# Weights and sums of a down stage stored as one run per partition, and four rounds of token sums moved from the down stage into the up stage, in a one-core encoder layer kernel

## The chip, the cores and the metric

The kernel runs on one core of a Trainium2 chip. The metric is the time of one execution on the device, in microseconds (us). The kernel before takes 2443.53 us, the median of three runs (2442.58 to 2444.98).

## The reference

The reference applies one encoder layer to two groups of tokens, x_prompt (256 tokens) and x_sample (1024 tokens), with the same weights. The model width is 1024. The layer ends in a gated feed-forward part, which is where all of the change lies:

```python
def encoder_layer(x, ...):
    h = rmsnorm(x, pre_mix_norm)
    z = h @ w_in + b_in                      # projections for both branches
    ya = windowed_gqa_attention(...)         # 16 heads of 64, window 128
    ym = bidirectional_mlstm(...)            # 4 heads of 256, chunks of 128
    merged = g_att * (ya @ w_att_branch) + g_mlstm * (ym @ w_mlstm_branch)
    x = x + rmsnorm(merged @ w_out, post_mix_norm)
    h2 = rmsnorm(x, pre_ffn_norm)
    a, gate = jnp.split(h2 @ w_ffn_up, 2, axis=-1)          # 1024 -> 2 * 2816
    a = centred_depthwise_conv(a, ffn_conv_w, ffn_conv_b)   # width 3
    f = jax.nn.gelu(a, approximate=True) * gate
    x = x + rmsnorm(f @ w_ffn_down, post_ffn_norm)          # 2816 -> 1024
    return x
```

## The kernel before, in words

All 1280 tokens are columns, and the features are the 128 partitions of a tile. Every product is computed three times over with operands split into a high and a low part (`x_hi*w_hi + x_lo*w_hi + x_hi*w_lo`), so each weight tile that arrives by DMA as `raw` is first copied by ScalarE into a rounded `hi` and then GpSimd (POOL) writes `lo = raw - hi`.

The last part of the kernel has two stages.

The up stage computes `h2 @ w_ffn_up`, the convolution, the gelu and the gate. After six tiles of a front part it works in 22 items (`ITEMS`). Items 0 to 15 (`BOTH` = 16) have seven products on two halves of the tokens (a 2x2 block scheme of the Strassen-Winograd kind: P1, P6, P5, P2, P7, P3, P4), the last six have one half only. The result f of each item is stored to DRAM in `f_scratch`.

The down stage computes `f @ w_ffn_down`. Its weights are 11 double tiles deep (`HT`) and 4 pairs of output tiles wide (`PAIRS`). For the 1024 sample tokens it also uses a 2x2 scheme. Of the seven block products two (with A11 and A12) are computed together with the prompt tokens' product in 16 steps (`STEPS`); four steps make a pair, and a step has three, three, three or two of the 11 double tiles (`SLICES`). The other five (`DOWN`) are computed in 20 blocks of 33 matmuls of 512 columns. These five need sums of weights (S1 to S4) and, on the token side, sums of tiles of f (T1 to T4). Who makes them:

- Weight sums: in step n - 2 VectorE (DVE) runs `weight_sums(n)` on the two freshly loaded `down_raw` tiles of step n into `s_stage`, and SyncE (SP) stores `s_stage` to `weight_sum_scratch` (`store_sums(n)`). GpSimd makes the low parts of step n only after `weight_sums(n)` has got far enough (`w_sum`), since the sums and the split read the same raw tiles. The first three steps' sums do not fit in there and are made in the up stage.
- Rounds: a round loads tiles into the single buffer `stage` (128 x 4 x 256), DVE makes the sums in place (`stage_sums`), and SP stores them. There is one buffer, so a round cannot load before the store of the round before has landed (`s_tst`). An "S" round makes weight sums of pair 0 (to `weight_sum_scratch`), a "T" round half of one double tile's token sums (to `side_sum_scratch`). `ROUNDS` (5 S and 10 T rounds) run in items 1 to 15 of the up stage, one to an item: SP loads round i at the end of item i and stores it in item i + 1. `ROUNDS_LATE` (12 T rounds) run in steps 2 to 13 of the down stage.

SP issues all of these transfers from one instruction stream, in the order of the code: an SP wait holds back every transfer behind it. In the down stage, one pass n of its loop (n = 4 to 15) does: wait for late round n - 5's sums and store them; `load_down(2n)`; wait for that store to land and load the next round; `store_sums(n - 1)`; `load_down(2n + 1)`. `load_down(d)` waits until TensorE is done with the tile six loads before (`DRING` = 6). DVE's stream in step n is: sums of late round n - 2, then `weight_sums(n + 2)`.

After the steps SP loads the T1 pieces (`load_piece`), and, once every weight sum has landed (`s_sst`), block after block (`load_block`, three buffers). A block's load waits until the block three before is used; ScalarE makes `block_h`, GpSimd `block_l`, TensorE then runs its 33 matmuls (`down_block`).

The layouts in DRAM before: `wdn` is (pair, 4 blocks A11 A12 A21 A22, 128, 11 x 128), so a load of a step takes two runs of 1,536 bytes (1,024 in the two-tile step) per partition. `weight_sum_scratch` is (pair, 4 sums, 128, 11 x 128): a step's store writes four runs of 1,536 bytes per partition, and a block's load reads one run of 5,632 bytes per partition. `side_sum_scratch` is (11, 4 sums, 128, 512): a round stores four runs of 1,024 bytes per partition, a piece's load reads one run of 2,048 bytes per tile and partition.

## Time and profile before

| | |
|---|---|
| median of three runs | 2443.53 us |
| the profiled execution | 2444.39 us |
| its span in the trace | 2442.8 us |
| TensorE (PE) busy | 2367.1 us, 97% of the span |
| VectorE, ScalarE, GpSimd busy | 1446.4, 902.6, 1225.0 us |
| all DMA | 282.18 MB, 116 GB/s over the span |

The profiled execution's time is that of the whole program; the span is what the trace shows of it, from the first instruction to the last, so 1.6 us lie around it. All times "at" which something happens are us from the start of the span. PE busy can hide little of what it waits for: matmuls are pipelined and their ends are modelled. The granted clock (PEclk) is given as a share of full speed; 1.00 is 2.4 GHz and 0.50 is 1.2 GHz.

### The profile page before, as it was taken

How to read it: one execution, taken by the hardware profiler on the slowest of the kernel's cores; microseconds unless marked ns; L12 is line 12 of the kernel's file. 1: busy time of each engine (PE TensorE's matmuls, PEld its weight loads, DVE VectorE, ACT ScalarE, POOL GpSimd, SP SyncE). 2: the span in 40 equal slices, each digit the busy share in tenths (PEclk: the TensorE clock that was granted, in tenths of full speed). 3: DMA queues.
4: the chain of work that ended last, by engine and by line, in shares of the span. 5: the costliest groups of instructions: out<-in, count | busy, mean ns of one | idle time of the engine just before them, and what ended most of it. 6: DMA issues, size and time to landing. Idle time of an engine off the chain costs nothing.

```text
span 2442.8 us, 36254 instructions
## 1 busy us (share of the span) xinstructions
PE 2367.1 (97%) x13524; PEld 2127.3 (87%) x13524; DVE 1446.4 (59%) x2538; ACT 902.6 (37%) x1832; POOL 1225.0 (50%) x1496
## 2 busy tenths in 40 slices
PE   7999999999999999999999999999999999997797
PEld 6888888888888888888888899999999999886676
DVE  6613467234762357544776625998777778844436
ACT  5212444224442244324543113653334334522332
POOL 3145530455205631165534378796555557844676
PEclk9999999999999999999999999999999999999899
DMA  3123211231122311223445444323333334688663
GB/s 135 50 101 95 66 35 35 97 98 45 40 57 84 100 40 35 74 90 109 147 148 168 134 143 154 120 76 120 115 113 104 114 107 146 208 259 271 245 223 117
DMA packets 181686, 282.18 MB, mean 116 GB/s; under 512 B 13176, under 2 KB 123096, under 8 KB 181512
## 3 DMA queue, kind: packets, MB, share of 16 engines
q1 hardware_dynamic: 141864, 252.73, 31.0%
q10 hardware_dynamic: 39648, 27.15, 4.3%
q8 instruction: 107, 1.75, 0.3%
q14 instruction: 67, 0.55, 0.1%
HBM read 200.07 MB, written 79.68 MB: 115 GB/s over the span
## 4 chain that ended last, share of the span: by engine, by line
PE 79%; DVE 7%; DMA 6%; DVEq 3%; POOL 3%; ACT 1%; issue 1%; SPq 0%; ACTq 0%; POOLq 0%
PE ps L3163 17%; PE ps L3165 17%; PE ps L3164 17%; PE ps L3209 3%; PE ps L3211 3%; PE ps L3210 3%; PE ps L3389 2%; PE ps L3299 2%; PE ps L3314 2%; PE ps L3409 2%; DMA side_sum_scratch<-stage 2%; DMA stage<-f_scratch 2%; PE ps L3664 1%; PE ps L3666 1%; PE ps L3665 1%; PE ps L3291 1%
## 5 line engine op out<-in xcount | busy, mean ns | idle before, releaser
L3163 PE MATMUL ps<-ht_h,unit_h 128*128 128x512 f32 (+1 forms) x1408 | 508.2, 361 | 0.3 <-issue 0.3
L3165 PE MATMUL ps<-ht_h,unit_l 128*128 128x512 f32 (+1 forms) x1408 | 498.3, 354 | 0.0
L3164 PE MATMUL ps<-ht_l,unit_h 128*128 128x512 f32 (+1 forms) x1408 | 498.1, 354 | 0.0
L1343 POOL TENSOR_TENSOR unit_h<-unit_raw,colt 128x256 fp32r<-128x256 f32 x320 | 203.6, 666 | 352.2 <-DMA unit_raw<-w 351.8
L3165 PEld LDWEIGHTS ps<-ht_h,unit_l 128*128 128x128 f32 x1408 | 266.0, 189 | 37.3
L3163 PEld LDWEIGHTS ps<-ht_h,unit_h 128*128 128x128 f32 x1408 | 266.3, 189 | 36.5 <-issue 0.7
L3164 PEld LDWEIGHTS ps<-ht_l,unit_h 128*128 128x128 f32 x1408 | 266.4, 189 | 35.7 <-issue 0.5
L1347 POOL TENSOR_TENSOR unit_l<-unit_raw,unit_h 128x256 fp32r<-128x256 f32 x320 | 246.0, 799 | 11.7 <-issue 0.4
L3163 PE MATMUL ps<-operands,unit_h 128*128 128x320 f32 (+1 forms) x740 | 230.5, 312 | 1.5 <-POOL sum_l L1513 1.0
L3165 PE MATMUL ps<-operands,unit_l 128*128 128x320 f32 (+1 forms) x740 | 229.4, 310 | 0.0
L3164 PE MATMUL ps<-operands,unit_h 128*128 128x320 f32 (+1 forms) x740 | 229.3, 310 | 0.0
L1513 POOL TENSOR_TENSOR unit_l<-unit_raw,unit_h 128x256 fp32r<-128x256 f32 x164 | 156.7, 981 | 94.8 <-DVE unit_raw L2834 94.8
L1513 POOL TENSOR_TENSOR sum_l<-sum_raw,sum_h 128x256 fp32r<-128x256 f32 x132 | 137.6, 1061 | 92.2 <-DVE sum_raw L2841 76.8
L1389 POOL TENSOR_TENSOR bw<-bw,mask 128x256 f32<-128x256 f32 x40 | 29.6, 742 | 286.9 <-DMA bw<-exponent_rows_scratch 286.9
L3163 PE MATMUL ps<-operands,sum_h 128*128 128x320 f32 (+1 forms) x456 | 142.0, 311 | 1.8 <-POOL sum_l L1513 1.6
L3163 PEld LDWEIGHTS ps<-operands,unit_h 128*128 128x128 f32 x740 | 139.4, 188 | 3.8 <-POOL unit_l L1513 2.5
L3165 PE MATMUL ps<-operands,sum_l 128*128 128x320 f32 (+1 forms) x456 | 141.3, 310 | 0.0
L3164 PE MATMUL ps<-operands,sum_h 128*128 128x320 f32 (+1 forms) x456 | 140.9, 309 | 0.0
L3164 PEld LDWEIGHTS ps<-operands,unit_h 128*128 128x128 f32 x740 | 139.4, 188 | 0.1
L3165 PEld LDWEIGHTS ps<-operands,unit_l 128*128 128x128 f32 x740 | 139.2, 188 | 0.0
L1552 POOL TENSOR_TENSOR block_l<-block_raw,block_h 128x256 fp32r<-128x256 f32 x120 | 107.6, 931 | 61.5 <-ACT block_h L1863 61.5
L2187 ACT ACTIVATE prob<-prob,small 128x384 f32<-128x384 f32 (+1 forms) x160 | 89.8, 563 | 115.0 <-DVE small L2551 115.0
(376 smaller groups left out, 5774.3 us busy)
## 6 DMA issues: line engine op xcount, KB each, us to landing
unit_raw<-w SPq DMA_DIRECT2D x149, 512.0 KB, 3.7
stage<-f_scratch SPq DMA_DIRECT2D x44, 256.0 KB, 3.7
side_sum_scratch<-stage SPq DMA_DIRECT2D x22, 512.0 KB, 3.4
block_raw<-weight_sum_scratch SPq DMA_DIRECT2D x16, 704.0 KB, 4.2
bw<-exponent_rows_scratch ACTq DMA_DIRECT2D x40, 256.0 KB, 3.7
down_raw<-wdn SPq DMA_DIRECT2D x24, 384.0 KB, 4.7
side_raw<-side_sum_scratch SPq DMA_DIRECT2D x12, 768.0 KB, 6.7
gate_scratch<-g_st SPq DMA_DIRECT2D x28, 256.0 KB, 3.5
```

What stands on the lines that cost most here:

```text
L1343: nc.gpsimd.tensor_tensor(unit_h[:, slot, k:k + 2], unit_raw[:, slot, k:k + 2], one_col.unsqueeze(2).to_broadcast([P, 2, P]), ALU.mult)
L1347: last = nc.gpsimd.tensor_tensor(unit_l[:, slot, k:k + 2], unit_raw[:, slot, k:k + 2], unit_h[:, slot, k:k + 2].bitcast(F32), ALU.subtract)
L1513: last = nc.gpsimd.tensor_tensor(lo[:, k:k + 2], raw[:, k:k + 2], hi[:, k:k + 2].bitcast(F32), ALU.subtract)
L1552: last = nc.gpsimd.tensor_tensor(blk_l[n][:, a:b], blk_raw[n][:, a:b], blk_h[n][:, a:b].bitcast(F32), ALU.subtract)
L2187: nc.scalar.activation(prob[:, r, a:b], prob[:, r, a:b], ACT.Exp, bias=small[:, 20 + r:21 + r], scale=HD ** -0.5, accum_out=small[:, 24 + ...
L3163: mm(out_ap, wh, hi(k + k_first), start=first and k == 0, stop=False, skip_group_check=skip)
L3164: mm(out_ap, wh, lo(k + k_first), start=False, stop=False, skip_group_check=skip)
L3165: ins = mm(out_ap, wl, hi(k + k_first), start=False, stop=last and k == kts - 1, skip_group_check=skip)
L3209: mm(ps[:, bank, :], ht_h[:, k, t], unit_h[:, 0:4, k], start=k == 0, stop=False)
L3210: mm(ps[:, bank, :], ht_h[:, k, t], unit_l[:, 0:4, k], start=False, stop=False)
L3211: ins = mm(ps[:, bank, :], ht_l[:, k, t], unit_h[:, 0:4, k], start=False, stop=k == KT - 1)
L3299: ins = mm(ps[:, 3 + d, 0:DH + 1], qw[:, d, dt], c_st[:, d, dt], start=False, stop=dt == 1)
```

## The change

Three things change.

1. Layouts with one run per partition. `wdn` becomes (pair, 2, 128, ...) with the pieces of a slice side by side, so a step's load is one run of 3,072 bytes per partition. `weight_sum_scratch` becomes (pair, 128, ...), so a step's store is one run of 6,144 bytes (4,096 in a two-tile step), for which `s_stage` has one view for each slice width. `side_sum_scratch` becomes (11, 2 halves, 128, 4 x 256): a round's store is one run of 4,096 bytes. In return a block's load is now two DMAs (three runs of 1,536 bytes per partition, and one of 1,024), and a T piece's load is two DMAs with runs of 1,024 bytes.
2. Rounds. The up stage takes 6 S and 14 T rounds (`ROUNDS_AT`), in two places of an item: the old one, and one in which SP loads and stores the round within the item, between the loads for products P2 and P4, with its sums behind the outer taps of the convolution on DVE. The down stage keeps 8 T rounds, in steps 2 to 9.
3. Order in the down stage. SP's pass n is now: `load_down(2n)`; the round's store; `store_sums(n - 1)`; `load_down(2n + 1)`; the next round's load. At the end, the last sums are stored before the T1 pieces are loaded, block 0 before the piece behind it, block 1 and block 2 wait for one use less, and ScalarE makes block 0's high part ahead of piece 3's.

The core of the diff:

```diff
-ROUNDS = [("S", 0, 2), ("S", 2, 4)] + [("T", m, r) for m in range(5) for r in range(2)]
-ROUNDS += [("S", 4, 6), ("S", 6, 8), ("S", 8, 9)]
-ROUNDS_LATE = [("T", m, r) for m in range(5, HT) for r in range(2)]
+ROUNDS_AT = {(1, 0): ("S", 0, 2), (1, 1): ("S", 2, 3), (2, 0): ("S", 3, 5), (3, 1): ("S", 5, 6), (4, 0): ("S", 6, 8),
+             (5, 1): ("S", 8, 9)}
+for _m in range(BOTH // 2 - 1):
+    ROUNDS_AT[(2 * _m + 2, 1)] = ("T", _m, 0)
+    ROUNDS_AT[(2 * _m + 3, 0)] = ("T", _m, 1)
...
+ROUNDS_LATE = [("T", m, r) for m in range(BOTH // 2 - 1, HT) for r in range(2)]
...
-    t_d = nc.dram_tensor("side_sum_scratch", (HT, 4, P, BT), F32).ap()
-    s_d = nc.dram_tensor("weight_sum_scratch", (PAIRS, 4, P, HT * P), F32).ap()
+    t_d = nc.dram_tensor("side_sum_scratch", (HT, 2, P, 4 * HALF), F32).ap()
+    s_d = nc.dram_tensor("weight_sum_scratch", (PAIRS, P, 4 * HT * P), F32).ap()
...
-                first = 0 if top else 2
-                sp.dma_start(du_raw[d % DRING][:, 0:2 * (b - a)].rearrange("p (b k) c -> p b (k c)", b=2),
-                             wdn[p, first:first + 2, :, a * P:b * P].rearrange("b p c -> p b c")
-                             ).then_inc(s_unit[d % SLOTS], 16)
+                sp.dma_start(du_raw[d % DRING][:, 0:2 * (b - a)].rearrange("p k c -> p (k c)"),
+                             wdn[p, 1 - top, :, 2 * a * P:2 * b * P]).then_inc(s_unit[d % SLOTS], 16)
...
                 if name in T_POS:
-                    src = t_d[a:b, T_POS[name]]
+                    at_pos = slice(HALF * T_POS[name], HALF * T_POS[name] + HALF)
+                    for r in range(2):
+                        sp.dma_start(slots_raw[(m, b - a)][:, :, 1, HALF * r:HALF * r + HALF],
+                                     t_d[a:b, r, :, at_pos].rearrange("u p t -> p u t")).then_inc(s_fl[k], 16)
+                    return
...
-                src = wdn[p, BLOCK_AT[name]] if name in BLOCK_AT else s_d[p, S_POS[name]]
-                sp.dma_start(blk_raw[bl % 3][:].rearrange("p k c -> p (k c)"), src).then_inc(s_unit[bl % 3], 16)
+                src, parts, pos = (wdn[p, 1], 2, 1) if name == "A22" else (s_d[p], 4, S_POS[name])
+                for a, b, n in ((0, 9, 3), (9, HT, 2)):
+                    sp.dma_start(blk_raw[bl % 3][:, a:b].rearrange("p (s k) c -> p s (k c)", k=n),
+                                 src[:, parts * a * P:parts * b * P].rearrange("p (s q c) -> p s q c", q=parts, c=n * P)
+                                 [:, :, pos]).then_inc(s_unit[bl % 3], 16)
...
-                if 0 < i <= len(ROUNDS):
-                    store_round(ROUNDS, i - 1)
+                if (i, 0) in ROUNDS_AT:
+                    store_round(ROUND_KEYS.index((i, 0)))
+                if (i, 1) in ROUNDS_AT:
+                    load_round(ROUND_KEYS.index((i, 1)))
+                    store_round(ROUND_KEYS.index((i, 1)))
...
             for n in range(4, STEPS):
                 r = n - 3 - LATE_FIRST
+                load_down(2 * n)
                 if 0 <= r < late:
-                    store_round(ROUNDS_LATE, r)
-                load_down(2 * n)
+                    sp.wait_ge(v_ts, len(ROUNDS) + r + 1)
+                    store_token_round(sp, *ROUNDS_LATE[r][1:])
+                store_sums(n - 1)
+                load_down(2 * n + 1)
                 if 0 <= r + 1 < late:
                     sp.wait_ge(s_tst, stored_rounds(len(ROUNDS) + r + 1))
-                    load_round(ROUNDS_LATE, r + 1)
-                store_sums(n - 1)
-                load_down(2 * n + 1)
...
+            store_sums(STEPS - 1)
+            sp.wait_ge(s_tst, stored_rounds(len(ROUNDS) + late))
             sp.wait_ge(s_used, ffn_used(U_DOWN + 2 * STEPS - 7))
-            for n in range(N_FIRST, N_FIRST + 2):
+            for n in range(N_FIRST, N_FIRST + 3):
                 load_piece(n)
-            sp.wait_ge(s_tst, stored_rounds(len(ROUNDS) + late))
-            load_piece(N_FIRST + 2)
-            store_sums(STEPS - 1)
             sp.wait_ge(s_used, ffn_used(U_DOWN + 2 * STEPS - 5))
             sp.wait_ge(s_sst, 16 * (STEPS - FIRST_SUMS))
             load_block(0)
...
                 for c in cs:
                     outer_taps(conv_of(i, c), item_tile(i), c, (1, 3)[c], (W0, F1)[c])
+                if (i, 1) in ROUNDS_AT:
+                    stage_sums(*ROUNDS_AT[(i, 1)], ROUND_KEYS.index((i, 1)) + 1)
```

How SP's stream changes is shown at three places. First, in the down stage: SP's instructions from the store of one late round to the load of the second next. Here `stage` is the round's buffer, `s_stage` the weight sums, `down_raw` the step's weights; line numbers of the changed kernel are its own. Before:

```order
L1165 DMA side_sum_scratch<-stage 128x4x256
L1100 DMA down_raw_231<-wdn 128x2x384
L1155 DMA stage<-f_scratch 128x2x256 x2
L1172 DMA weight_sum_scratch<-s_stage 128x4x384
L1100 DMA down_raw_232<-wdn 128x2x384
L1165 DMA side_sum_scratch<-stage 128x4x256
L1100 DMA down_raw_233<-wdn 128x2x384
L1155 DMA stage<-f_scratch 128x2x256 x2
```

The same place now:

```order
L771 DMA side_sum_scratch<-stage 128x1024
L1282 DMA weight_sum_scratch<-s_stage_217 128x1536
L1118 DMA down_raw_231<-wdn 128x768
L767 DMA stage<-f_scratch 128x2x256 x2
L1118 DMA down_raw_232<-wdn 128x512
L771 DMA side_sum_scratch<-stage 128x1024
L1282 DMA weight_sum_scratch<-s_stage_217 128x1536
L1118 DMA down_raw_233<-wdn 128x512
L767 DMA stage<-f_scratch 128x2x256 x2
```

The load of a round stood ahead of the weight sums' store and one weight load, and stands behind both now; the other weight load has moved ahead of the round's store.

Second, SP at the end of the 16 steps. Before:

```order
L1165 DMA side_sum_scratch<-stage 128x4x256
L1144 DMA side_raw_3_175<-side_sum_scratch 128x3x512
L1144 DMA side_raw_3_181<-side_sum_scratch 128x3x512
L1144 DMA side_raw_2_184<-side_sum_scratch 128x2x512
L1172 DMA weight_sum_scratch<-s_stage 128x4x256
L1182 DMA block_raw_241<-weight_sum_scratch 128x1408
L1144 DMA side_raw_3_177<-side_sum_scratch 128x3x512
```

Now:

```order
L1282 DMA weight_sum_scratch<-s_stage_216 128x1024
L1158 DMA side_raw_3_175<-side_sum_scratch 128x3x256 x2
L1158 DMA side_raw_3_181<-side_sum_scratch 128x3x256 x2
L1158 DMA side_raw_2_184<-side_sum_scratch 128x2x256 x2
L1203 DMA block_raw_242<-weight_sum_scratch 128x3x384
L1203 DMA block_raw_242<-weight_sum_scratch 128x256
L1158 DMA side_raw_3_177<-side_sum_scratch 128x3x256 x2
```

The last round's store is gone from here, and the last weight sums' store stands ahead of the three pieces that it stood behind.

Third, SP in two neighbouring items of the up stage (`unit_raw` are the weights of an item to come). Before:

```order
L1089 DMA unit_raw<-w 128x1024
L1165 DMA side_sum_scratch<-stage 128x4x256
L1089 DMA unit_raw<-w 128x1024
L1155 DMA stage<-f_scratch 128x2x256 x2
L1114 DMA f_scratch<-cv_149 128x256
L1115 DMA f_scratch<-cv_149 128x383
L1124 DMA f_scratch<-cv_150 128x641
```

Now:

```order
L1108 DMA unit_raw<-w 128x1024
L767 DMA stage<-f_scratch 128x2x256 x2
L771 DMA side_sum_scratch<-stage 128x1024
L1108 DMA unit_raw<-w 128x1024
L767 DMA stage<-f_scratch 128x2x256 x2
L1131 DMA f_scratch<-cv_149 128x256
L1132 DMA f_scratch<-cv_149 128x383
L1141 DMA f_scratch<-cv_150 128x641
L1108 DMA unit_raw<-w 128x1024
L771 DMA side_sum_scratch<-stage 128x1024
```

A whole round, load and store, now stands between the two weight loads of the even items, and the item's second weight load is behind its store.

## Rows read from the trace of the kernel before

**Rows 1.** The page: span and engines, busy us (share) and instructions.
```profile
span 2442.8 us, 36254 instructions
PE 2367.1 (97%) x13524; PEld 2127.3 (87%) x13524; DVE 1446.4 (59%) x2538; ACT 902.6 (37%) x1832; POOL 1225.0 (50%) x1496
```

**Rows 2.** Windows: length, busy of PE, PEld, DVE, ACT, POOL, then PEclk, DMA share, GB/s.
```profile
1800.00:1850.00 50.00, 50.00 (x341) 50.00 (x340) 37.06 (x56) 19.54 (x37) 26.53 (x28) 1.00 0.34 111
2109.36:2253.02 143.66, 128.62 (x774) 114.26 (x774) 75.89 (x120) 41.51 (x54) 74.27 (x82) 0.96 0.82 266
2253.02:2271.90 18.88, 0.00 (x0) 0.03 (x1) 11.30 (x9) 11.18 (x14) 8.97 (x7) 0.63 0.93 342
```

**Rows 3.** Waits of PE, 2040 to 2443: us in total, times, longest.
```profile
PE ps L3664 <- POOL block_l L1552: 20.8, 3, 18.9
PE ps L3664 <- POOL down_l L1544: 14.5, 8, 3.4
```

**Rows 4.** Timeline of PE: start, us, engine, line, operation, names, idle before.
```profile
2143.35 0.31 PE L3664 MATMUL ps<-side,down_h 128*128 128x256 f32 x1
2164.11 0.28 PE L3664 MATMUL ps<-side,down_h 128*128 128x256 f32 x1
2172.53 0.28 PE L3664 MATMUL ps<-side,down_h 128*128 128x256 f32 x1
2209.28 0.28 PE L3664 MATMUL ps<-side,down_h 128*128 128x256 f32 x1
2218.43 0.36 PE L3664 MATMUL ps<-side,down_h 128*128 128x256 f32 x1 [3.38 <-POOL down_l L1544]
2271.90 0.77 PE L3664 MATMUL ps<-side,block_h 128*128 128x512 f32 x1 [18.88 <-POOL block_l L1552]
2328.23 0.47 PE L3664 MATMUL ps<-side,block_h 128*128 128x512 f32 x1 [1.34 <-POOL block_l L1552]
```

**Rows 5.** Timeline of SP: issues of transfers, the late rounds and what is between.
```profile
2139.30 0.36 SPq L1165 DMA_DIRECT2D side_sum_scratch<-stage  x1
...
2161.89 0.87 SPq L1155 DMA_DIRECT2D stage<-f_scratch  x2
...
2167.36 0.36 SPq L1165 DMA_DIRECT2D side_sum_scratch<-stage  x1
...
2204.58 0.36 SPq L1165 DMA_DIRECT2D side_sum_scratch<-stage  x1
```

**Rows 6.** Timeline of DVE: sums of a late round, and weight sums.
```profile
2140.94 0.94 DVE L2975 TENSOR_TENSOR s_stage<-down_raw,s_stage 128x384 f32<-128x384 f32 x1
...
2165.57 0.43 DVE L2950 TENSOR_TENSOR stage<-stage 128x256 f32<-128x256 f32 x1 [3.61 <-DMA stage<-f_scratch]
...
2214.35 0.56 DVE L2970 TENSOR_TENSOR s_stage<-down_raw 128x384 f32<-128x384 f32 x1 [0.59 <-DMA down_raw<-wdn]
```

**Rows 7.** DMA issues, 2144 to 2253: KB each, median us from issue to landing.
```profile
weight_sum_scratch<-s_stage SPq DMA_DIRECT2D x8, 768.0 KB, 5.2
side_sum_scratch<-stage SPq DMA_DIRECT2D x11, 512.0 KB, 3.4
```

**Rows 8.** Windows in which one kind of transfer ran: runs of 1,536 bytes, then 2,048.
```profile
2165.25:2166.75 1.50, 1.50 (x15) 1.50 (x15) 1.11 (x3) 0.00 (x0) 0.08 (x1) 1.00 1.03 357
2259.00:2261.00 2.00, 0.00 (x0) 0.00 (x0) 0.00 (x0) 0.90 (x1) 0.00 (x0) 0.50 1.04 402
```

**Rows 9.** The chain of waits, 2245 to 2272: start, us, what.
```profile
2245.84 8.07 DMA weight_sum_scratch<-s_stage
...
2261.59 1.27 ACT block_h L1863
2262.93 8.73 POOL block_l L1552 x6
```

**Rows 10.** Waits of DVE in the up stage, 1650 to 2000: us in total, times, longest.
```profile
DVE sum_raw L2831 <- PE ps L3165: 34.4, 14, 2.6
```

More of the change, by code:

```diff
@@ L247, in kept_read, with piece_dmas @@
     return conv_of(i - 2, c) + 1
+def piece_dmas(n):
+    return 1 + (SIDE_PIECES[n][0] == "fA" or SIDE_PIECES[n][0] in T_POS)
 def piece_landed(n):
-    return n % PIECE_SEMS, 16 * sum(1 + (SIDE_PIECES[k][0] == "fA") for k in range(n % PIECE_SEMS, n + 1, PIECE_SEMS))
+    return n % PIECE_SEMS, 16 * sum(piece_dmas(k) for k in range(n % PIECE_SEMS, n + 1, PIECE_SEMS))
 def conv_of(i, c):
@@ L268, in slice_of, with slice_around @@
     return SLICES[n % len(SLICES)]
-def round_dmas(r):
-    return 1 + (r[0] == "T")
+def slice_around(u):
+    return next((a, b) for a, b in SLICES if a <= u < b)
 def added(q):
@@ L752, in side_tile, with load_token_round, store_token_round @@
         return slots[(m, b - a)][:, u - a, part]
+    def load_token_round(eng, m, r):
+        for k in range(2):
+            src = f_d[2 * SUBS[m] + k, :, SEQ_A:T].rearrange("p (h r t) -> p h r t", h=2, r=2)
+            eng.dma_start(stage[:, 2 * k:2 * k + 2], src[:, :, r]).then_inc(s_tl, 16)
+    def store_token_round(eng, m, r):
+        eng.dma_start(t_d[m, r].rearrange("p (k t) -> p k t", k=4), stage[:]).then_inc(s_tst, 16)
     def stat_of(g):
@@ L1152, in load_round @@
+            def load_round(r):
+                kind, a, b = ROUNDS[r]
+                if r == 0:
+                    sp.wait_ge(q_acc[1], 2 * (KT - 1))
+                else:
+                    sp.wait_ge(s_tst, stored_rounds(r))
+                if kind == "T":
+                    for c in range(2):
+                        sp.wait_ge(s_f[c], stored(c, 2 * a + 1))
+                    load_token_round(sp, a, b)
                     return
+                a0, b0 = slice_around(a)
                 for k in range(2):
-                    src = f_d[2 * SUBS[a] + k, :, SEQ_A:T].rearrange("p (h r t) -> p h r t", h=2, r=2)
@@ L1175, in load_block, with store_round @@
+            def store_round(r):
+                kind, a, b = ROUNDS[r]
+                sp.wait_ge(v_ts, r + 1)
+                if kind == "T":
+                    store_token_round(sp, a, b)
+                    return
+                a0, b0 = slice_around(a)
+                sp.dma_start(s_d[0, :, 4 * a0 * P:4 * b0 * P].rearrange("p (q c) -> p q c", q=4)
+                             [:, :, (a - a0) * P:(b - a0) * P], stage[:, :, 0:(b - a) * P]).then_inc(s_tst, 16)
             def load_block(bl):
@@ L1239, in _ @@
                     load_down(first + 1)
[L1240 to L1249 removed]
+                if (i + 1, 0) in ROUNDS_AT:
+                    load_round(ROUND_KEYS.index((i + 1, 0)))
             load_down(4)
@@ L2934, in piece_lo, with stage_sums @@
                                 slots[(m, b - a)][:, :, 0].bitcast(F32), ALU.subtract).then_inc(d_lo, 1)
[L2936 to L2938 removed]
+            def stage_sums(kind, a, b, n):
                 width = (b - a) * P if kind == "S" else HALF
[L2940 removed]
+                dve.wait_ge(s_tl, 32 * n)
                 x11, x12, x21, x22 = (stage[:, k, 0:width] for k in range(4))
@@ L3066, in _ @@
             piece_lo(8)
-            landed = sum(round_dmas(r) for r in ROUNDS)
             late = {1: range(15, N_FIRST), 13: range(N_FIRST, N_FIRST + 3), 14: range(N_FIRST + 3, N_FIRST + 6),
```

80 lines of the change are left out of this document (27 added, 53 removed).

## Prediction

> **What bounds the kernel now.** I read the page first, then windows by stage, then TensorE's waits, and last the timelines of the engines around its gaps. The page shows TensorE (PE) busy for 97% of the span [rows 1]: what a change can win lies in the other 3%, unless it removes matmuls, and this one removes none. The windows say where the 3% is. In the up stage PE is full and the DMA engines are busy a third of the time; in the 16 down steps PE is busy 128.6 of 143.7 us with the DMA at 0.82; and then nothing runs on PE for 18.9 us [rows 2]. The waits name the releasers: `down_l` for 14.5 us in the steps, `block_l` for 18.9 us before the first block [rows 3].
>
> The steps. A three-tile step takes 8.4 us when nothing holds it (2164.11 to 2172.53) [rows 4]; a two-tile step has two thirds of that, 5.6. From step 4 (2143.35) to step 11 (2209.28) PE passes seven steps, 56 us of work, in 65.9 us [rows 4]. What sets this pace is the chain of late rounds: load, sums on VectorE (DVE), store, load. I number them 0 to 11. Round 0 is stored at 2139.30 and round 7 at 2204.58 [rows 5]: a period of 9.33 us, against 7.7 us of matmuls in an average step (four steps, 30.8 us). DVE works in order, the weight sums of step n stand behind late round n - 4, GpSimd's low parts stand behind the weight sums, and PE starts step n 4.1 us after these begin (2214.35, 2218.43) [rows 4, 6].
>
> The gap. The last late round, number 11, comes at the pace of the chain, and SP has the last weight sums' store behind it and behind three pieces. That store takes 8.07 us to land, `block_raw` can only then be loaded, and ScalarE and GpSimd need until 2271.9 [rows 9].
>
> **The change part by part.** I write S for the store of late round 7, at 2204.58 before.
>
> *Period of the rounds.* The eight late rounds that are left still run in a chain, and its order in SP's stream is new: after a round's store come the weight sums' store, a weight load, and only then the next round's load. Counted from a round's store, the weight sums end at +2.6 (2140.94 + 0.94 against 2139.30) [rows 5, 6], so their store is issued at +2.7. The three transfers are 768, 384 and 512 KB, together 1.70 MB. Transfers of 1,536-byte runs went at 357 GB/s with all engines busy, 2,048-byte runs at 402 [rows 8]; the sums and the weights have longer runs now, the round's load has not, and I take 385: 4.4 us. The latency outside the moving is 1.9 us (a 512 KB store lands after 3.4, of which 1.5 are its bytes at 357) [rows 7, 8]. So the round lands at +9.0, and from landing to the issue of its store pass 1.8 us (2165.57 to 2167.36) [rows 5, 6]: a period of 10.8. Two of the seven periods meet a two-tile step's smaller load and one its smaller sums, about 2 us in all, so 10.5 on average; I take 10.4, between this and what the order would give if the load didn't queue at all. The chain becomes slower by 1.1 us a round: before, the round's load had nothing ahead of it and 3.7 us passed from its issue to the sums (2161.89, 2165.57) [rows 5, 6]; now 1.2 MB are ahead of it. Round 0 I leave where it was, plus 0.3 (its load is issued later, but DVE was busy with pieces). S is then at 2139.6 + 73 = 2212.6, 8 us later than before, and step 11 starts 4.0 later, at 2216.6 instead of 2209.3: +7.3 us. Bounds: a period of 9.3 (nothing queues) gives S at 2205 and +0; one of 12.3 (the sums' store has to land by its 5.2 us of [rows 7] first, and 0.9 MB at 357 follow) gives 2226 and +20.
>
> *Four late rounds fewer.* From step 12 on no round stands in the chain. A step's weights then need: previous sums end, store and load issued (0.9), landing behind the store (some 4.2), sums (2.6), 7.7 together, about PE's own pace; so the steps 11 to 15 take their 36.4 us of work (5.6 + 3 x 8.4 + 5.6) and 0.3 more. Before they took 43.7 (2209.28 to 2253.02) [rows 2, 4]: -7.0 us. The waits in them [3.38 in rows 4] go, and with them the stretches at the lower clock that the mean of 0.96 shows [rows 2].
>
> *The gap before block 0.* The last weight sums end at about S + 29; steps end at S + 40.7. The store is issued at once, then three pieces (2.1 MB, 5.6 us at 385 behind 0.5 MB), block 0 is loaded at S + 32 and queues behind them: S + 40.3 landed. ScalarE takes 1.3, GpSimd 8.7 when DVE works beside it [rows 9], 6 when not; 8 gives S + 49.7, a gap of 9 us in place of 18.9. What was behind one another (round 11, pieces, store, load) mostly lies beside steps 13 to 15 now. Block 0's high part ahead of piece 3's saves 1.5 us more of ScalarE, which is in the 1.3. The lower clock at the restart (0.63 in the mean of the gap [rows 2]) I leave as it was. -9.9 us; bounds -5 (the pieces' landing holds ScalarE) and -13.
>
> Together, block 0 starts at S + 49.7 = 2262.3: +7.3 - 7.0 - 9.9 = -9.6 us.
>
> *Blocks.* Each of the 20 loads is two DMAs with shorter runs, and each T piece too. Two buffers lie ahead, 15 us, so most of it is covered by other blocks' matmuls. It shows where PE already waits for `block_l`, 1.34 us at 2328.23 and twice less [rows 3, 4]: a second issue of 0.4 and 5 to 10% on the bytes of the pieces in front, at three or four places: +2.3 us (0 to +7; the upper end is 2 us at every place where GpSimd needs 7 to 8 us). The first thing I see in the trace speaks for the small price: a pair of `stage` loads is issued within 0.87 us and both land 3.7 us after the first [rows 5, 6], so a second DMA overlaps the first.
> The Trainium skill speaks against this edit: "DMA: Bandwidth & Descriptors", section Rules for kernel authors, wants small transfers coalesced into large ones, and its section on the anatomy of a DMA gives each a fixed cost of about 2 us. By that, paid in full at four places, the blocks would cost 8 us and not 2.3; by the row above it is not paid in full.
>
> *Up stage.* Five more rounds, of about 3 us of DVE each beside GpSimd. DVE is busy 37 of 50 us there and waits up to 2.6 us for PE in each item [rows 2, 10]. SP holds the second weight load of an item until the in-item round is stored, some 6 us; the weights are used an item of nearly 25 us later. I take +0.5 for the first items, which carry two rounds each (0 to +8; below 0 is excluded, since PE is full). The larger runs in the loads there are hidden.
>
> Sum: -9.6 + 2.3 + 0.5 = -6.8 us. The span goes from 2442.8 to 2436.0 and the profiled execution from 2444.39 to 2437.6, as 1.6 us lie around the span. The median of before lies 0.9 below its profiled execution: 2436.7.
>
> **Rivals.**
> A, the chain keeps its old period. For it: the two weight loads spread over both halves of a period, and stores begin to move sooner than loads. Against: 1.2 MB are ahead of the load in one queue. S at 2205, so 7.5 us less: 2429.
> B, slower: the round's load waits in the queue for more than I count, with a period of 12.3. For it: the DMA share is 0.82 already and the sums' store lands only after 5.2 us [rows 2, 7]. Against: no transfer then runs beside the round's store. Each 0.1 us of the period is 0.7 us of time, it decides from 11.4 on, and at 12.3 the time is 2443.5 + 6.5 = 2450.
> C, the split loads hold the blocks: GpSimd's 8 us and 1 or 2 us more of landing at each of 20 blocks exceed the 15 us of two buffers. At eight of them 1 us each: 2443 to 2446. Against: PE waits for `block_l` only three times now.
> D, the in-item rounds hold DVE or the weights in the up stage. At items 1 to 5, with both places filled, and then in every second item, 0.5 to 1 us: 2442 to 2446. Against: the 2.6 us.
>
> **How the numbers follow.** The forecast's own terms have 0.45, A 0.17, B 0.15, C 0.11, D 0.12. A difference of 0.2% (4.9 us) is about what a measurement of this kernel can tell from none. Faster by more, below 2438.6: most of the forecast's (0.35), A (0.17) and a part of C and D (0.05): 0.57. Within 0.2%: 0.08 of the forecast, 0.02 of B, and half of C and D: 0.21. Slower, above 2448.4: B from 12 us on, C and D at their upper ends, 0.22. The range is 2427 (A, with a shorter gap) to 2449 (B); the forecast's own is 2431 to 2442.
>
> **What would show it.** Right: the stores of late rounds 0 and 7 about 73 us apart, no DVE wait for `down_raw` before the weight sums of steps 4 to 11, step 11 later than 2214, the steps after it without gaps of over 1 us, a gap of 7 to 12 us before block 0, and 171 to 175 us from block 0 to the end. Wrong: rounds closer than 9.5 us (then A) or wider than 11.4 (B); more than 4 us lost in the blocks (C); PE idle between 1650 and 2000 where it is full now (D), which would also shift all that follows.

## The result: slower by 0.38%, and the profile after

The changed kernel takes 2454.4 us (median of six runs, 2449.46 to 2456.72); the kernel before took 2444.28 in the six runs beside them (2442.58 to 2447.01). The ratio of the means is 1.0038, with a 95% interval of 1.0028 to 1.0048. The forecast was 2436.7 with a range to 2449: the sign is wrong, and the time lies outside the range. The profiled execution took 2453.26, with a span of 2451.4, 8.6 us longer than before.

First the page of the changed kernel, the lines that answer to [rows 1]:

```profile
span 2451.4 us, 36308 instructions
PE 2371.1 (97%) x13524; PEld 2130.5 (87%) x13524; DVE 1433.1 (58%) x2542; ACT 902.3 (37%) x1832; POOL 1221.8 (50%) x1496
```

Then its windows, with the columns of [rows 2]: the same 50 us of the up stage, the 16 steps, and the gap before block 0.

```profile
1800.00:1850.00 50.00, 50.00 (x341) 50.00 (x341) 35.59 (x56) 19.11 (x37) 26.17 (x28) 1.00 0.32 111
2109.70:2262.22 152.52, 130.23 (x774) 115.83 (x774) 65.38 (x103) 39.55 (x53) 73.76 (x82) 0.96 0.66 224
2262.22:2273.84 11.62, 0.01 (x1) 0.03 (x1) 7.39 (x6) 7.93 (x6) 6.89 (x6) 0.61 1.09 354
```

The up stage took its five additional rounds (20 in place of 15) without loss: PE is full as before, and step 0 starts 0.34 us later (2109.70 for 2109.36). The steps lost 8.9 us (152.5 for 143.7), although the DMA engines were less busy in them, 0.66 for 0.82. Four rounds are gone from there. So bandwidth over the whole stage is not what is short: the steps wait for certain transfers. The gap shrank by 7.3 us. The waits of PE from 2040 to the end (total, times, longest) say what it waited for; they answer to [rows 3]:

```profile
PE ps L3685 <- POOL down_l L1565: 21.0, 10, 4.7
PE ps L3685 <- POOL block_l L1573: 17.9, 4, 11.6
```

`down_l` cost 14.5 us before; `block_l` cost 20.8, of which 18.9 were the gap. Who holds GpSimd is seen one engine further, in what DVE waited for between 2140 and 2225. Before:

```profile
DVE stage L2950 <- DMA stage<-f_scratch: 29.4, 9, 4.3
DVE s_stage L2970 <- DMA down_raw<-wdn: 14.4, 9, 3.1
```

After:

```profile
DVE stage L2970 <- DMA stage<-f_scratch: 48.8, 8, 7.8
```

No wait of DVE for the weights is left in this stretch. The waits for a round's load were there before, 3.3 us each, and are 6.1 us each now. The load holds DVE, which works in order, and so the weight sums and GpSimd's low parts behind them. SP's timeline shows why (start, duration, issue); it answers to [rows 5]:

```profile
2141.95 0.33 SPq L771 DMA_DIRECT2D side_sum_scratch<-stage  x1
2144.55 0.32 SPq L1282 DMA_DIRECT2D weight_sum_scratch<-s_stage  x1
2144.97 0.38 SPq L1118 DMA_DIRECT2D down_raw<-wdn  x1
2145.39 1.52 SPq L767 DMA_DIRECT2D stage<-f_scratch  x2
...
2152.93 0.33 SPq L771 DMA_DIRECT2D side_sum_scratch<-stage  x1
...
2220.36 0.33 SPq L771 DMA_DIRECT2D side_sum_scratch<-stage  x1
```

and DVE's timeline has the moment at which the load is there:

```profile
2151.14 0.43 DVE L2970 TENSOR_TENSOR stage<-stage 128x256 f32<-128x256 f32 x1 [6.62 <-DMA stage<-f_scratch]
```

From the issue to the sums pass 5.75 us (2145.39 to 2151.14), where before it was 3.68 [rows 5, 6]. Rounds 0 and 7 are stored at 2141.95 and 2220.36, which is a period of 11.20 us; the seven are 11.0, 12.0, 10.7, 9.7, 12.2, 11.0 and 11.9.

Last, PE at the end of the steps and in the blocks (the bracket is the idle time before), beside [rows 4]:

```profile
2223.04 0.38 PE L3685 MATMUL ps<-side,down_h 128*128 128x256 f32 x1 [0.54 <-POOL down_l L1565]
...
2273.84 0.77 PE L3685 MATMUL ps<-side,block_h 128*128 128x512 f32 x1 [11.62 <-POOL block_l L1573]
...
2332.95 0.73 PE L3685 MATMUL ps<-side,block_h 128*128 128x512 f32 x1 [3.45 <-POOL block_l L1573]
```

Step 11 starts at 2223.04, 13.8 us later than before. The steps 11 to 15 give 4.6 back (39.2 us to 2262.22, for 43.7), the gap 7.3, so block 0 starts 1.9 us later. From there to the end it is 177.6 us in place of 170.9, 6.7 more. 1.9 and 6.7 are the 8.6 of the span.

### The profile page after: what moved, and what is told of

The parts are those of the page before. It is cut to its first block, busy times and chain, and to the rows that moved or that the text cites. A ratio compares the mean times of both kernels' runs of the same rounds, so it can differ in the third digit from the quotient of the medians.

```text
span 2451.4 us, 36308 instructions
## 1 busy us (share of the span) xinstructions
PE 2371.1 (97%) x13524; PEld 2130.5 (87%) x13524; DVE 1433.1 (58%) x2542; ACT 902.3 (37%) x1832; POOL 1221.8 (50%) x1496
## 4 chain that ended last, share of the span: by engine, by line
PE 78%; DVE 8%; DMA 5%; DVEq 3%; POOL 2%; ACT 1%; issue 1%; SPq 1%; ACTq 0%; POOLq 0%
PE ps L3184 17%; PE ps L3186 17%; PE ps L3185 17%; PE ps L3230 3%; PE ps L3232 3%; PE ps L3231 3%; PE ps L3410 2%; PE ps L3320 2%; PE ps L3335 2%; PE ps L3430 2%; DMA stage<-f_scratch 2%; PE ps L3312 1%; PE ps L3685 1%; PE ps L3686 1%; PE ps L3687 1%
```

## The experiments

Ten further kernels ran. They combine three parts of the change: the order of the steps' loop, the layouts, and the moved rounds with the new order after the loop. The moved rounds are in all ten, and the order after the loop too, but for e7, which changes it. The period is the time from the store of round 0 to that of round 7, divided by seven. "To the end" is the span less the start of block 0. All columns but the last two come from one profiled execution of each kernel. Each ratio is to the kernel before as it ran beside that kernel; its medians there were 2444.28 (changed), 2445.68 (e1 to e4), 2444.72 (e5 to e8) and 2445.66 (e9, e10), so ratios compare better across rows than medians.

| kernel | period | gap | block 0 | to the end | span | median | ratio, 95% interval |
|---|---|---|---|---|---|---|---|
| before | 9.33 | 18.9 | 2271.9 | 170.9 | 2442.8 | | |
| changed | 11.20 | 11.6 | 2273.8 | 177.6 | 2451.4 | 2454.4 | 1.0038 (1.0028, 1.0048) |
| e1, load first | 9.63 | 12.1 | 2261.3 | 176.8 | 2438.1 | 2440.5 | 0.9982 (0.9973, 0.9991) |
| e2, sums' layout old | 11.47 | 12.4 | 2275.5 | 172.6 | 2448.1 | 2452.9 | 1.0029 (1.0017, 1.0040) |
| e3, e1 with all layouts old | 10.10 | 12.3 | 2266.5 | 172.3 | 2438.7 | 2441.1 | 0.9983 (0.9974, 0.9992) |
| e4, all layouts old | 11.55 | 12.2 | 2275.7 | 171.9 | 2447.6 | 2450.4 | 1.0020 (1.0011, 1.0029) |
| e5, all layouts and loop old | 9.35 | 10.0 | 2260.8 | 171.7 | 2432.5 | 2432.7 | 0.9952 (0.9939, 0.9964) |
| e6, sums' layout and loop old | 9.07 | 12.9 | 2259.0 | 173.2 | 2432.2 | 2434.2 | 0.9959 (0.9946, 0.9971) |
| e7, e5 with pieces early | 9.16 | 9.0 | 2255.0 | 171.1 | 2426.1 | 2430.7 | 0.9940 (0.9928, 0.9953) |
| e8, one load behind | 10.56 | 11.6 | 2266.5 | 177.0 | 2443.5 | 2446.0 | 1.0003 (0.9994, 1.0012) |
| e9, e5 with blocks in two loads | 9.28 | 11.9 | 2260.5 | 181.1 | 2441.6 | 2444.5 | 0.9993 (0.9983, 1.0004) |
| e10, loop old | 9.01 | 10.9 | 2258.6 | 174.3 | 2432.9 | 2435.5 | 0.9961 (0.9948, 0.9973) |

How far can one profile be trusted? e5, e7 and e9 are the same program up to the end of the steps' loop, and their periods are 9.35, 9.16 and 9.28, with round 7 stored at 2205.76, 2202.59 and 2204.04. So 0.2 us of a period and 3 us of a starting point can be scatter, and differences of that size below are only hints.

### Theory and rival

The theory: the time is lost because the round's load has the sums' store and a weight load ahead of it in one queue, and because a block comes in two DMAs. The rival: the long runs of the new layouts, the 6,144-byte ones of the sums' store above all, move slowly and set the period.

**e1**, the changed kernel with the round's load first:

```diff
-                store_sums(n - 1)
-                load_down(2 * n + 1)
                 if 0 <= r + 1 < late:
                     ...
                     load_token_round(sp, *ROUNDS_LATE[r + 1][1:])
+                store_sums(n - 1)
+                load_down(2 * n + 1)
```

> The changed kernel with one edit: in the down stage the next late round's load stands again ahead of the weight sums' store and the second weight load. Layouts, rounds and the rest as changed. Theory (the round's load queues behind 1.2 MB): the period of the late rounds falls from 11.2 to about 9.4 us, the store of late round 7 comes at about 2206 instead of 2220, DVE waits for down_raw again before the weight sums, block 0 starts near 2262 instead of 2274, and the time is about 2442. Rival (the layouts set the period, the long store runs at half rate above all): the period stays above 10.8 and the time is above 2450.

This move takes 13.3 us from the span, and the ratios of the two kernels are far apart (0.9982 and 1.0038). The timelines of SP and DVE in this kernel show it directly:

```profile
2138.53 0.33 SPq L771 DMA_DIRECT2D side_sum_scratch<-stage  x1
2141.13 0.89 SPq L767 DMA_DIRECT2D stage<-f_scratch  x2
2142.07 0.47 SPq L1282 DMA_DIRECT2D weight_sum_scratch<-s_stage  x1
```

```profile
2144.86 0.43 DVE L2970 TENSOR_TENSOR stage<-stage 128x256 f32<-128x256 f32 x1 [3.76 <-DMA stage<-f_scratch]
```

The load is used 3.73 us after its issue again (2141.13 to 2144.86), for 5.75 in the changed kernel. Over the seven periods the mean from issue to use is 3.80 us here and 6.02 in the changed kernel; from the round's store to the load's issue it is 3.97 and 3.39, and from use to the next store 1.87 and 1.79. So all of the loss lies between issue and use. The block stage stays close to where it was: 176.8.

**e2**, the changed kernel with the old layout of the weight sums alone. Their store has runs of 1,536 bytes again, and a block is one DMA (those of A22 still two):

```diff
-    s_d = ...("weight_sum_scratch", (PAIRS, P, 4 * HT * P), F32).ap()
+    s_d = ...("weight_sum_scratch", (PAIRS, 4, P, HT * P), F32).ap()
...
-                sp.dma_start(s_d[p, :, 4 * a * P:4 * b * P], s_stage[b - a][:] ...)
+                sp.dma_start(s_d[p, :, :, a * P:b * P].rearrange("b p c -> p b c"), s_stage[b - a][:])
...
+                if name != "A22":
+                    sp.dma_start(blk_raw[bl % 3][:] ..., s_d[p, S_POS[name]])
```

> The changed kernel with only the weight sums' layout as before: four runs of 1,536 bytes per partition in a step's store, one run of 5,632 bytes and one DMA in 16 of the 20 blocks' loads. Weights and token sums keep one run per partition, token pieces two DMAs. Theory (half rate of the 6,144-byte runs while loads follow): the period falls from 11.2 to 10.5, late round 7 comes 5 us earlier, and two of the blocks' lost 6.7 us come back at least: about 2446. Rival (the split token pieces cost the blocks' time, the run length of the sums nothing): above 2452.

The period is 11.47, no shorter than with the long runs (11.20). The rival has fallen (in e2's own expectation it is what is called the theory). The block stage is 5.0 us shorter in the profile (172.6), which points to this layout for its loss. The medians do not show it: the intervals of e2 and the changed kernel overlap, and e2's profiled execution is the lowest of its six runs, 2.8 us under their median.

**e4** has the new order and none of the new layouts, and **e3** adds the round's load first to it:

```diff
-                sp.dma_start(du_raw[d % DRING][:, 0:2 * (b - a)] ..., wdn[p, 1 - top, :, 2 * a * P:2 * b * P])
+                sp.dma_start(du_raw[d % DRING][:, 0:2 * (b - a)] ..., wdn[p, first:first + 2, :, a * P:b * P] ...)
...
-    t_d = ...("side_sum_scratch", (HT, 2, P, 4 * HALF), F32).ap()
+    t_d = ...("side_sum_scratch", (HT, 4, P, BT), F32).ap()
```

> The changed kernel with all three DRAM layouts as before (weights, weight sums, token sums; blocks and token pieces in one DMA each), the order of SP and DVE as changed. Theory: the new order keeps a period of 10.4 to 10.8 us, since the queue is the cause, but the stores lose the slow stretches of the long runs (0.5 to 0.8 us a period) and the blocks cost 171 us instead of 177.6; time about 2443. If the layouts cost nothing in the rounds: period 11.2 or longer, and only the blocks' 4 to 6 us come back, 2448.

> Layouts and the round loop's order as in the kernel before; what is left of the change is the 20 rounds in the up stage and 8 in the down stage, and the new order at the end of the steps and of ScalarE's block 0. Theory (order and layouts both cost, the moved rounds and the end pay): period 9.3 us, late round 7 at about 2205, the gap before block 0 at 10 to 12 us instead of 18.9, 171 us from block 0 to the end, time about 2430. Rival (the end of the steps doesn't depend on the rounds, or the rounds of the up stage cost there): 2440 or more.

With e1 and the changed kernel these make a square. The order costs 13.3 us of span with the new layouts and 8.9 with the old (2447.6 less 2438.7). The layouts cost 3.8 under the new order (2451.4 less 2447.6; the two intervals just touch) and nothing under the other. The order is the larger part and has the sign of the whole. e4's theory was wrong about the period: it gave 10.4 to 10.8, and with the old layouts the period is 11.55, so the long runs cost nothing in the rounds. And e3 came out 11 us above what its theory gave it: with the load first its period is still 10.1. One difference from the old loop was left in it, the first weight load of a pass, which stands ahead of the round's store.

**e8** asks for the part of a single transfer. It is the changed kernel with only the weight load of 384 KB (256 in two-tile steps) put back behind the round's load:

```diff
                 store_sums(n - 1)
-                load_down(2 * n + 1)
                 if 0 <= r + 1 < late:
                     ...
+                load_down(2 * n + 1)
```

> The changed kernel with all its layouts; in the loop only the second weight load (384 KB) goes back behind the round's load, while the weight sums' store (768 KB) stays ahead of it. Theory (the round's load pays for the bytes ahead of it in the queue): period 10.2 us instead of 11.2, late round 7 at 2213, time about 2447. Rival (the wait for the weight sums in SP's stream, and not the bytes, delays the load): the period stays above 10.9 and the time above 2451.

The period falls by 0.64 us, from 11.20 to 10.56, round 0 comes 2.9 earlier (2139.09), and the span falls by 7.9. The rest of the way to e1, the store of 768 KB, is 0.93 of the period. So both transfers count, but less than their bytes at the forecast's 385 GB/s would (1.0 and 2.0 us). Of the 0.64, 0.37 is an earlier issue of the load (3.02 us after the round's store on average, for 3.39) and 0.27 a shorter time from issue to use (5.75 for 6.02). The rival, SP's wait for the weight sums, is not the cause: e8 has that wait ahead of the load and issues it earlier than e1 (3.02 us after the store, for 3.97), and loses 1.95 us between issue and use (5.75 for 3.80).

**e5** is e3 with that weight load behind the round's store, so that the whole loop is the one of before:

```diff
-                load_down(2 * n)
                 if 0 <= r < late:
                     ...
                     store_token_round(sp, *ROUNDS_LATE[r][1:])
+                load_down(2 * n)
```

> Only the rounds are moved (20 in the up stage, 8 in the down stage), with the new order at the end of the steps: layouts as before, and now the whole loop of the down stage in the order of before, the round's store ahead of load_down(2n) too. Theory (each 384 KB that stand ahead of a round's store or load cost about 1 us of the period): the period falls from the 10.1 us of the run with load_down(2n) ahead of the store to 9.3, late round 7 at about 2205, block 0 at about 2260, time about 2434. Rival (load_down(2n) ahead of the store costs nothing, the 10.1 is scatter or comes from elsewhere): period above 9.8 and 2440.

The period is 9.35, that of before, and the time 2432.7, 0.48% faster than before. That is what moving the rounds and the new order after the loop are worth together; no run has one without the other. The weight load ahead of the round's store costs 0.75 us a period with the old layouts (10.10 less 9.35) and 0.62 with the new (e1 less e10), as long as the round's load stands first behind the store. There the next load has to wait for the store to land: from the round's store to that load's issue pass 4.53 us on average in e3 and 3.36 in e5.

**e6** has the old loop with the new layouts of weights and token sums (of the diff of e4 it has the lines with a minus), and **e7** is e5 with the three pieces ahead of the last sums' store:

```diff
-            store_sums(STEPS - 1)
             sp.wait_ge(s_tst, stored_rounds(len(ROUNDS) + late))
             sp.wait_ge(s_used, ffn_used(U_DOWN + 2 * STEPS - 7))
             for n in range(N_FIRST, N_FIRST + 3):
                 load_piece(n)
+            store_sums(STEPS - 1)
```

> As the run before it, but with one run per partition for the weights and the token sums; only the weight sums keep the layout of before, with one DMA for 16 of the 20 blocks' loads. Theory (long runs are worth 0.3 to 0.4 us a period where weights and token sums are concerned, split token pieces cost 1 us in the blocks): period 9.0 to 9.3, time within 2 us of the run before it, about 2433. Rival (only the weight sums' long runs helped, or the split pieces cost more): 2436 or more.

> As e5 (moved rounds, old layouts, old loop), and the three T1 pieces are loaded ahead of the last weight sums' store, while SP would wait for those sums. Theory (block 0's load queues behind the pieces' 2.1 MB, which is the part of the gap that was sized too small): block 0's load lands 4 us earlier, the gap before block 0 falls from about 12 to 8 us, and the time is 4 us below e5. Rival (the gap is set by GpSimd's and ScalarE's part or by the sums' store): the gap stays within 1 us of e5's.

e6 is not told apart from e5: the intervals overlap. Its period is 0.28 us shorter, little more than the scatter, and its gap and blocks are longer. In e7's timeline of SP the three pieces go out 6.5 us ahead of the last sums' store, and nothing is left between that store and block 0's load:

```profile
2230.99 2.91 SPq L1158 DMA_DIRECT2D side_raw<-side_sum_scratch  x3
2237.53 0.36 SPq L1281 DMA_DIRECT2D weight_sum_scratch<-s_stage  x1
2242.20 0.33 SPq L1198 DMA_DIRECT2D block_raw<-weight_sum_scratch  x1
```

Block 0's load takes 4.2 us from issue to landing in place of 8.6, as the theory said. But the gap is only 1.0 us shorter than in e5, the bound that the rival named: the last sums are stored 8.5 us before the steps end (10.6 in e5), and this store takes 4.6 us to land (3.4). The median is 2.0 us lower, and again the intervals overlap. e7 has the lowest time of the case and is faster than the kernel before and the changed one. How much of it is the pieces' place is not settled: of the 6.4 us of span between e5 and e7, 3.2 are there at round 7's store, before the two differ.

**e10** has all the layouts of the changed kernel, and the old loop (the edits of e1 and e5 in it). **e9** separates what e2 could not, the number of DMAs from the length of the runs. It is e5, old layouts throughout, with each block's load cut in two:

```diff
-                sp.dma_start(blk_raw[bl % 3][:].rearrange("p k c -> p (k c)"),
-                             wdn[p, 3] if name == "A22" else s_d[p, S_POS[name]])
+                src = wdn[p, 3] if name == "A22" else s_d[p, S_POS[name]]
+                for a, b in ((0, 9), (9, HT)):
+                    sp.dma_start(blk_raw[bl % 3][:, a:b].rearrange("p k c -> p (k c)"), src[:, a * P:b * P])
```

> The kernel with four rounds fewer and the old layouts and loop (span 2432.5, blocks 171.7 us from the first one to the end), with one edit: each of the 20 block loads is two DMAs, of 4,608 and 1,024 bytes per partition, in place of one of 5,632. Theory A: what the changed kernel loses in the blocks (177.6 in place of 171.9 with old layouts) is the price of the second DMA. Then the blocks take 175 to 178 here and the time is 2436 to 2438. Theory B: it is the price of the 1,536-byte runs that the sums' new layout gives the loads. Then the blocks stay at 171 to 173 and the time at 2432 to 2434, and the pieces' second DMA has no part in it either.

> The changed kernel with all its layouts and DMAs, and only the loop over the steps in the order of before (the round's store, a weight load, the next round's load, the sums' store, a weight load). The kernel with old layouts in this order has rounds 9.35 us apart, block 0 at 2260.8, 171.7 us of blocks and a span of 2432.5. Theory: order alone sets the pace of the rounds and the layouts alone cost in the blocks, so the rounds are 9.0 to 9.4 apart, block 0 starts at 2258 to 2261, the blocks take 176 to 178 and the time is 2436 to 2440. Rival: the two multiply (the block loss came from the late start of the pieces' chain), and the blocks take 172 to 174: 2431 to 2434.

e9 takes 181.1 us from block 0 to the end, for 171.7 in e5, with runs as long as 4,608 bytes. The medians are 11.9 us apart and no run of e9 is as fast as the slowest of e5. So a second DMA for each block is enough to lose this time, and more than twice what was expected (175 to 178). What its waits of PE in the blocks look like, e9's first and then e5's at the same block:

```profile
2320.98 0.77 PE L3686 MATMUL ps<-side,block_h 128*128 128x512 f32 x1 [5.09 <-POOL block_l L1574]
```

```profile
2318.73 0.47 PE L3684 MATMUL ps<-side,block_h 128*128 128x512 f32 x1 [1.57 <-POOL block_l L1572]
```

The chain of waits of each, cut to this block: in e9

```profile
2301.38 0.48 SPq L1200
2301.91 7.89 DMA block_raw<-weight_sum_scratch
2309.82 1.39 ACT block_h L1885
2311.28 9.56 POOL block_l L1574 x6
```

and in e5

```profile
2302.23 6.88 DMA block_raw<-weight_sum_scratch
2309.14 1.39 ACT block_h L1883
2310.60 8.00 POOL block_l L1572 x6
```

The load is issued behind four pieces, in e5 0.9 us behind them, when its buffer comes free, in e9 at once. From its first issue to its landing it takes 8.4 us in two parts and 6.9 in one, and GpSimd takes 1.56 more for its part. With the 0.85 that it was issued earlier, that makes 2.25 at the block's start (2320.98 for 2318.73). The matmul there also takes 0.77 us and not 0.47, which the section on the hardware comes back to.

e10 has a period of 9.01, the shortest of all, as the theory said, but only 174.3 us of blocks where it gave 176 to 178. Its time, 2435.5, lies between the two ranges that were set. So the layouts cost 2.6 us in the blocks here, 4.5 in e1 against e3, and 5.7 in the changed kernel against e4. The number of DMAs is the same in all three. The fourth block's chain shows part of what else sets the size. In the changed kernel:

```profile
2314.97 6.81 DMA block_raw<-weight_sum_scratch
2321.80 1.39 ACT block_h L1884
2323.26 9.55 POOL block_l L1573 x6
```

The two parts land 7.2 us after the first issue (at 2314.56), and in e10 7.0 us, hardly later than the one part in e5. But GpSimd needs 9.55 us here and 8.01 in e10 for the same six instructions, and PE waits 3.45 and 1.68 us. What makes GpSimd's part long or short was not tried. So the second DMA is shown to be enough for a loss (e9), but at this block of the changed kernel it is not the later landing that makes most of it.

## Why the prediction was wrong, point by point

**The step that failed first: "Period of the rounds".** The mechanism was right, the size was not. The chain was forecast at 10.4 us and ran at 11.20; over seven periods that is 5.4 of the 7.8 us by which round 7 was late (2220.36 for 2212.6). The other 2.35 are round 0, given 0.3 for its later load but stored 2.65 later than before. The reason given was that DVE was busy with pieces anyway. But the load is issued at 2134.54 now, behind the weight sums' store, for 2125.62 before, and DVE, done with the pieces, waits 1.46 us for it, where it did not wait before.

The first full period fits the forecast: the round was to land at +9.0 and the next store to come at +10.8, and it was at +9.2 and +11.0. That match is partly luck. The four periods between three-tile steps are 11.0, 12.0, 12.2 and 11.0, with a mean of 11.5, and the 10.8 is 0.7 too small for them. The discount for two-tile steps was nearly right: the three periods with a smaller load or smaller sums (10.7, 9.7 and 11.9) come to 2.4 us less than three of the others, for 2 forecast. Only the last 0.1, taken off for a value "between", had no ground. All of the miss lies between the sums' store and the round's landing, forecast at 6.3 us and measured at 6.6 and 7.6 in the first two periods. Windows over one period, then over the next, from the round's load on (the last column is GB/s):

```profile
2145.40:2147.00 1.60, 1.07 (x9) 1.10 (x10) 0.00 (x0) 0.00 (x0) 1.60 (x3) 1.00 1.07 342
2147.00:2149.00 2.00, 2.00 (x19) 2.00 (x19) 0.00 (x0) 0.00 (x0) 0.86 (x2) 1.00 0.92 261
2149.00:2151.10 2.10, 2.10 (x17) 1.97 (x16) 0.00 (x0) 1.30 (x3) 0.00 (x0) 1.00 1.07 393
```

```profile
2157.00:2159.00 2.00, 2.00 (x18) 2.00 (x18) 0.00 (x0) 0.00 (x0) 1.83 (x3) 1.00 0.99 298
2159.00:2161.00 2.00, 2.00 (x19) 2.00 (x19) 0.00 (x0) 0.00 (x0) 0.00 (x0) 1.00 1.01 354
2161.00:2163.00 2.00, 2.00 (x12) 1.70 (x11) 0.00 (x0) 0.85 (x1) 0.00 (x0) 1.00 0.52 192
```

385 GB/s was assumed; the four of these windows with a DMA share of 0.99 or more have a mean of 348. At that rate the 1.70 MB of the forecast take 4.9 us and not 4.4 (an estimate). In the last window of the second period the DMA share is down to 0.52, and from 2161.9 to the sums at 2163.14 next to nothing moves, so not all of that time is bytes. Why two of the four full periods are 1 us longer than the others was not settled; e2 and e4, with shorter runs, have the same pattern (12.3 and 12.2 in the second period), so it is not the new layouts.

Rival B had this sign and this place. It was to decide from 11.4 on, and the chain stayed 0.2 below that: a time above B's 2450 came from B's mechanism at a smaller size and from round 0 and the three terms below together. The first weight load of a pass, now ahead of the round's store, got no term either. e5 against e3 prices it at 0.75 us a period, but only where the round's load waits for the round's store to land. In the changed kernel that load is issued 0.8 us after the weight sums' store, which waits for the sums at +2.6, so no run shows that this term would have been more than nothing there. Step 11 started 2.7 us after round 7's store and not 4.0 after it, which gave 1.3 back.

**Four late rounds fewer.** -7.0 forecast, -4.6 measured. Steps 13 to 15 run without a gap, as forecast; step 12 still waited 2.19 us, since its second weight load was issued behind round 7's store and the next sums' store, at 2222.85. "Without gaps of over 1 us" was a sign of the forecast, and it did not hold. That the moved rounds are worth something is right: e5 has the whole gain.

**The gap.** -9.9 forecast, -7.3 measured. Block 0 was to start 49.7 us after round 7's store and starts 53.5 after it. The last sums are stored at +32.2 (2252.58) and not at +29. The four steps' sums behind round 7's came 7.54 us apart (the stores at 2222.43 and 2252.58), close to the 7.7 forecast for them; +29 was an error of the working, since four times 7.7 behind +2.1 is +33. What follows them is near the forecast, issue of block 0's load to landing 8.1 us for 8.3, and GpSimd 6.89 for 8.

**Blocks.** +2.3 forecast, +6.7 measured, at the upper end of the range given. This is the second step that failed, and more than 4 us lost in the blocks was the sign of rival C. Its direction was right; a small price at three or four places was not. The term counted the queue alone, read from a pair of loads landing 3.7 us after the first issue. It left out that GpSimd's part could grow (9.55 us at the fourth block) and that a long wait lowers TensorE's clock: PE waited 3.45, 1.21 and 1.62 us for `block_l` in the blocks, 6.3 in all for 1.9 before, and 3.4 us at the lower clock followed the first of them. The prediction also misread its row: of the three waits of [rows 3] one is the gap itself, so PE waited twice in the blocks (1.34 and 0.56 us), and not three times.

The Trainium skill has the rule in "DMA: Bandwidth & Descriptors", section Rules for kernel authors: coalesce many small transfers into one large one; it calls them mostly overhead only under 64 KB. The case agrees in direction and goes further: e9 lost 9.4 us to nothing but the cut, although its two parts are 576 and 128 KB. The 2 us of fixed cost that the prediction took from the same page stand there for transfers issued from GpSimd, and these are issued from SP. The 8 us that it gave for the rule in full were nearer to the 6.7 measured than the 2.3 it took, but no run shows 2 us at each of four places, so that nearness is luck.

**Up stage.** +0.5 forecast, +0.3 measured. Right, and rival D is out: DVE's longest wait for the raw sums there is 2.6 us as before, and PE is full from 1650 to 2000.

Against the forecast's own terms the span is 15.4 us longer (2451.4 for 2436.0): 6.5 up to step 11 (2223.04 for 2216.6), 2.4 in the steps after it, 2.6 in the gap, 4.4 in the blocks, less 0.5 that stood for the up stage (its 0.3 are in the 6.5).

Of the signs that were set, some held. DVE did not wait for `down_raw` in front of weight sums, step 11 came later than 2214, and the gap of 11.6 us was within 7 to 12. But stores 73 us apart, and 171 to 175 us from block 0, did not come: they were 78.4 and 177.6.

## What to carry to other kernels

In one stream of transfers, place each by when its reader needs it, not by when its data is ready: the load on which the longest chain waits goes first, a store that nobody waits for goes behind it, and so does a prefetch with room. Price each transfer ahead of such a load, also one that only changes places with a store, and check the price on more than one period. A layout that makes stores long by making the loads of a later stage two DMAs moves the cost to where the buffers may have no room; here the period was 0.3 to 0.5 us shorter with the new layouts, little above the scatter, and the blocks lost as much over the whole stage or more.

## What the runs showed of the hardware

TensorE's clock can make a wait cost more than its length. After the wait of 5.09 us in e9 the granted clock is 0.53 for the next 5.28 us, which is about the level of 1.2 GHz; after the wait of 1.57 us at the same block of e5 it stays at 1.00, the level of 2.4 GHz:

```profile
2320.98:2326.26 5.28, 5.28 (x13) 4.17 (x14) 0.14 (x1) 0.61 (x1) 5.28 (x9) 0.53 0.94 306
```

```profile
2318.73:2324.00 5.27, 5.27 (x23) 4.39 (x24) 2.07 (x2) 1.39 (x1) 5.27 (x7) 1.00 1.00 350
```

In the same time PE did 13 matmuls of 512 columns and not 23, ten matmuls or 2.3 us at the 0.23 us of one at full speed. So the wait cost 5.1 and the clock 2.3 more. In the changed kernel the wait of 3.45 us at 2332.95 was followed by 3.40 us at 0.51, and e1's of 3.10 us at the same block by 3.40 us at 0.56; e10's of 1.68 us left the clock at 1.00. That is part of why the blocks cost less in e10. Shorter waits were followed by a fall too: the one of 2.17 us at 2355.67 in e9 by 4.33 us at 0.61. Of e9's 9.4 us in the blocks, some 6.5 are more waiting, and the lower clock behind two of the waits is enough for the rest.

GpSimd's six instructions for a block (128x256 each) vary as much as the transfers do: 3.92 us at 2286.69 in the kernel before, with VectorE busy 0.69 us beside them, 8.00 in e5 and 9.56 in e9 at the fourth block, with VectorE busy 6.66 and 8.23 us.

e9's times spread more than any other's: its eleven runs lie within 12.1 us, where the eleven of e3 and of e1 lie within 8.0 and 8.6. Whether the split loads are the reason was not settled.
